# Three small reorderings in a two-block transformer kernel: dummy matmuls after the weight waits, low-half subtractions ahead of the attention copies, one weight split after the residual

## The diff under test

There are three edits. In `first_tiles` the dummy matmuls move from before the waits for the weights of the first tiles to behind them, and the start of the first tile ahead of them goes. At the end of `wout0` of layer 0, unit up+1 (the second `up0` tile) is split by ScalarE after the residual and not before its last part; VectorE makes the low half of up+1 no more in the residual but in the layer norm behind the low half of operand part 6, together with the one of up+2. In the attention loop of layer 0, VectorE makes the low halves one in each filler, and the low halves of the attention output (`mla_low`), ahead of the two value copies and not behind them. The number of splits and low halves is the same.

```diff
@@ first_tiles (TensorE)
             tiles = []
-            start_tile(F[names[0][0]])
-            keep_clock(F[names[0][0]], idle)
             for name, count in names:
...
                     start_tile(t)
+            keep_clock(tiles[0][0], idle)
             for k in range(KD):
                 ready(k)
@@ after the mixer of layer 0 (ScalarE)
             residual(f"wout{l}", l, 2, n, SQB, pl.last(f"mo{l}.7"),
                      {5: lambda: narrow(up1, 0), 6: lambda: narrow(up1 + 1, 0), 7: lambda: narrow(up1 + 2, 0)} if l else
-                     {m: (lambda m=m: [split(n_split[0]) for _ in range(1 + m // 7)]) for m in range(1, KD)})
+                     {m: lambda: split(n_split[0]) for m in range(1, KD)})
             if l:
                 narrow(up1 + 3, 0)
             else:
+                split(up + 1)
                 split(up + 2)
@@ attention loop (VectorE)
                 if name == "co" and q % 4 >= 2:
                     next(co)
                 if l == 0:
+                    lows(n_low[0])
                     ada_slot()
...
                 for name, q in fillers[u // 2]:
                     filler(name, q)
-                value(u)
-                value(u + 1)
-                if l == 0:
-                    lows(n_low[0] + len(fillers[u // 2]) - 1)
                 if l == 0 and u >= 22 and u % 4 == 2:
                     mla_low((u - 22) // 2)
                     mla_low((u - 22) // 2 + 1)
+                value(u)
+                value(u + 1)
@@ residual and layer norm (VectorE)
                 if l == 0 and m:
-                    lows(n_low[0] + m // 7)
+                    lows(n_low[0])
...
                     if l:
                         narrow(up1 + 3, 0)
                     else:
                         lows(n_low[0])
+                        lows(n_low[0])
```

## The program it belongs to

```python
def _attend(qn, qr, kn, kr, v):
    s = (jnp.einsum('bhqd,bhkd->bhqk', qn, kn, preferred_element_type=jnp.float32)
         + jnp.einsum('bhqd,bkd->bhqk', qr, kr, preferred_element_type=jnp.float32)) * MLA_SCALE
    pr = jax.nn.softmax(s, axis=-1)
    return jnp.einsum('bhqk,bhkd->bhqd', pr.astype(v.dtype), v)

def _merge_branches(pt, ys, p):
    g_a, g_b, g_c = jnp.split(jax.nn.sigmoid(pt[10]), 3, axis=-1)
    return (g_a * ys[0] + g_b * ys[1] + g_c * ys[2]) @ p['w_out']

def _conv_ffn(h, p):
    u = _depthwise_conv(h @ p['ffn_wup'], p['ffn_dw'], p['ffn_db'])
    g, v = jnp.split(u, 2, axis=-1)
    return (jax.nn.silu(g) * v) @ p['ffn_wdown']

def _trunk_layer(x, xc, mod, cmod, p, cos, sin, last):
    shift1, scale1, gate1, shift2, scale2, gate2 = [m[:, None, :] for m in jnp.split(mod, 6, axis=-1)]
    ...
    y, yc = _token_mixer(x * (1 + scale1) + shift1, xc * (1 + cscale1) + cshift1, p, cos, sin, last)
    x = _layer_norm(DN_ALPHA * x + gate1 * y, p['ln1_g'], p['ln1_b'])
    x = _layer_norm(DN_ALPHA * x + gate2 * _conv_ffn(x * (1 + scale2) + shift2, p), p['ln2_g'], p['ln2_b'])
    ...
```

## The kernel as it stood

| what | value |
|---|---|
| time, median of 3 runs | 3122.41 us (3120.17 to 3122.6) |
| the profiled execution's own time | 3120.17 us |
| its span | 3118.4 us |
| TensorE (PE) matmul busy | 2954.2 us, 95% |
| VectorE (DVE) busy | 1752.2 us, 56% |
| ScalarE (ACT) busy | 1207.1 us, 39% |
| granted TensorE clock, mean | 0.981 |
| chain that ended last | PE 77%, DVE 11%, ACT 5%, issue 4%, DMA 2% |

### Profiler output for the unedited kernel

How to read it: one execution, slowest core, us unless ns; L and a number is a source line. 1 busy time by engine, 2 the same in 40 slices (tenths; PEclk the granted TensorE clock), 3 DMA queues, 4 the chain that set the end, 5 groups by cost and what they waited for, 6 DMA issues and landing times.

```text
span 3118.4 us, 41783 instructions
## 1 busy us (share of the span) xinstructions
PE 2954.2 (95%) x16861; PEld 2334.1 (75%) x16861; DVE 1752.2 (56%) x2957; ACT 1207.1 (39%) x1973; POOL 275.4 (9%) x148
## 2 busy tenths in 40 slices
PE   7998899999999899999999999999999998999998
PEld 3666554446777688785888857889997998897997
DVE  4148867754434777634277953179643554545554
ACT  2033421144443533324043043177545444434444
POOL 2000000000000000000000000000030442320442
PEclk8999999999999999999999999999999999989999
DMA  7223324423335223232232432355642564422662
GB/s 243 81 68 95 95 68 135 135 80 112 123 111 173 68 95 101 90 93 69 81 81 82 135 98 81 124 165 174 190 149 82 164 183 127 136 88 78 176 178 94
DMA packets 419618, 366.64 MB, mean 118 GB/s; under 512 B 20261, under 2 KB 392582, under 8 KB 419172
## 3 DMA queue, kind: packets, MB, share of 16 engines
q1 hardware_dynamic: 416928, 359.11, 37.2%
q0 software_dynamic: 1472, 4.47, 0.4%
q10 hardware_dynamic: 1028, 0.39, 0.1%
HBM read 360.80 MB, written 3.15 MB: 117 GB/s over the span
## 4 chain that ended last, share of the span: by engine, by line
PE 77%; DVE 11%; ACT 5%; issue 4%; DMA 2%; POOL 0%; SPq 0%; POOLq 0%; DVEq 0%; ACTq 0%
PE banks L1129 9%; PE banks L875 7%; PE banks L969 6%; PE banks L1001 6%; PE banks L1003 5%; PE banks L1002 5%; PE banks L992 4%; PE banks L1391 3%; DVE conv_out L2642 3%; PE banks L887 2%; PE banks L889 2%; PE banks L888 2%; PE banks L1382 2%; ACT narrow_hi L1641 1%; PE banks L1092 1%
## 5 line engine op out<-in xcount | busy, mean ns | idle before, releaser
L2432 DVE TENSOR_TENSOR narrow_lo<-wring,narrow_hi 128x1024 fp32r<-128x1024 f32 (+1 forms) x212 | 268.9, 1271 | 379.3 <-ACT narrow_hi L1641 378.9
L1001 PE MATMUL banks<-operand_narrow,narrow_hi 128*128 128x256 f32 x1312 | 388.7, 296 | 24.7 <-POOL narrow_lo L845 9.9
L1641 ACT ACTIVATE narrow_hi<-wring 128x1024 fp32r<-128x1024 f32 (+2 forms) x312 | 309.0, 998 | 225.5 <-PE banks L1003 140.3
L845 POOL TENSOR_TENSOR narrow_lo<-wring,narrow_hi 128x1024 fp32r<-128x1024 f32 x100 | 251.3, 2516 | 1422.0 <-ACT narrow_hi L1641 1422.0
L1003 PE MATMUL banks<-operand_narrow,narrow_lo 128*128 128x256 f32 x1312 | 372.7, 284 | 0.0
L1002 PE MATMUL banks<-operand_narrow,narrow_hi 128*128 128x256 f32 x1312 | 372.7, 284 | 0.0
L2642 DVE SCALAR_TENSOR_TENSOR conv_out<-conv_in,vectors,conv_out 128x512 f32<-128x512 f32 (+1 forms) x464 | 286.7, 618 | 15.3
L1001 PEld LDWEIGHTS banks<-operand_narrow,narrow_hi 128*128 128x128 f32 x1312 | 252.9, 193 | 37.9 <-POOL narrow_lo L845 12.9
L1002 PEld LDWEIGHTS banks<-operand_narrow,narrow_hi 128*128 128x128 f32 x1312 | 253.0, 193 | 1.9 <-issue 0.2
L1003 PEld LDWEIGHTS banks<-operand_narrow,narrow_lo 128*128 128x128 f32 x1312 | 252.9, 193 | 0.0
L1382 PE MATMUL banks<-operand_a,wring 128*128 128x512 f32 (+1 forms) x512 | 172.6, 490 | 6.1 <-DVE conv_in L2660 6.1
(11 more groups left out here) (431 smaller groups left out, 6109.4 us busy)
## 6 DMA issues: line engine op xcount, KB each, us to landing
wring<-in_w_in_dram SPq DMA_DIRECT2D x52, 1024.0 KB, 5.3
wring<-in_w_ada_dram SPq DMA_DIRECT2D x48, 1024.0 KB, 5.3
wring<-in_ffn_wup_dram SPq DMA_DIRECT2D x44, 1024.0 KB, 5.1
wring<-in_w_ff_in_dram SPq DMA_DIRECT2D x32, 1024.0 KB, 5.4
wring<-in_w_ff_out_dram SPq DMA_DIRECT2D x32, 1024.0 KB, 5.6
wring<-in_ffn_wdown_dram SPq DMA_DIRECT2D x32, 704.0 KB, 4.4
wring<-in_w_in_dram SPq DMA_DIRECT2D x36, 512.0 KB, 4.8
wring<-in_w_in_dil_dram SPq DMA_DIRECT2D x18, 1024.0 KB, 5.0
```

The source lines that it names most:

```text
L845: pool.tensor_tensor(NL[:, v % 4, 0:kn, :], w, NH[:, v % 4, 0:kn, :].bitcast(F32), ALU.subtract).then_inc(ev("narrow_lo_pool"), 1)
L1001: pe.matmul(out, wh, a[:, 0:SEQ], start=first, stop=False)
L1641: act.activation(dst, src, f, **kw).then_inc(*inc)
L2432: tt(NL[:, v % 4, 0:kn, :], w, NH[:, v % 4, 0:kn, :].bitcast(F32), ALU.subtract).then_inc(ev("narrow_lo"), 1)
```

## Forecast, written ahead of the run

The prediction took TensorE to bound nearly all of the kernel. It added 15 us at the first up0 tiles and 13 us in the attention loop to 3122, making 3150 us, and predicted 3149 us, range 3134 to 3159.

## Timing with the edit

Slower: a run takes 1.3% more time than it did.

| | before | changed |
|---|---|---|
| median | 3122.51 us (3120.17 to 3125.68, 4 runs) | 3164.15 us (3161.44 to 3164.73, 4 runs) |
| ratio, 95% interval | | 1.0131 [1.0113, 1.0148] |
| the profiled execution's own time | 3120.17 us | 3165.07 us |

A forecast was written before the change was run, and what follows sets the result against it.

The forecast's parts named there:

- The bound: Both places of the change: TensorE is close to full there, so what stops it is lost.
- The first `up0` tiles: First two up0 tiles: low half ends at 1073.9 us, then dummies and 48 products run exposed; dense tiles start 15 us later.
- The attention loop: Value copies in 16 pairs: they slip behind low halves that wait for the split, some 13 us in all.
- the one near 782 us: Attention-loop pair: split ends at 781.9 us, low half at 783.1, so the copy slips 0.7 us from 782.46.
- the one near 878 us: Attention-loop pair: low half ends at 882.1 us, copy slips 3.2 us from 878.89, with about 0.3 us of slack.
- the sum over the other pairs: Attention loop: not given separately; all 16 pairs together were estimated at some 13 us.
- the subtractions for the attention output: Attention loop: two subtractions of 0.7 us, added in two of the 16 pairs, within the 13 us.
- The start of layer 1: First tile of layer 1: the prediction names no cost here.
- The sum: Whole kernel: 3122 + 15 + 13 = 3150 us, given as 3149; slower 0.95, same 0.03, faster 0.02.

## Afterwards

### Why the forecast had the direction right and the size too small

The kernel got 41.6 us slower (3122.51 to 3164.15 us, ratio 1.0131 [1.0113, 1.0148]) because two of its three edits put a piece that TensorE soon needs behind later work of VectorE, and the third puts dummy matmuls, which had run in idle time, behind a wait, where nothing hides them. The start of the same matmul in both traces shows where: 18.0 us in the attention loop, 16.3 us at the first two `up0` tiles, 6.3 us at the start of layer 1. The forecast had named the first two, at 13 and 15 us, and left the third out.

**The bound.** That TensorE limits both places and that a stop there is never made good was right. Between the first `up0` tiles and the end of the feed-forward part, 350 us, the lag changed by 0.0 us. In three traces of other variants it fell by 1.4 to 1.5 us there: in them the granted clock stays at 1.00 where in the kernel before it falls near 1309 us (0.83 from 1305 to 1315 us). That is no slack of the program.

**The first `up0` tiles, forecast 15 us, measured 16.3.** The forecast was that the low half of the second tile would end at 1073.9 us on the clock of the old trace, that six dummy matmuls (12 records) would then take 6.2 to 6.8 us and the 48 products 11.0. The low half ended at 1073.9, the dummies took 7.3 us to the first product and the 48 products 11.6. Added up, the forecast's terms end at 1091.1 to 1091.7 us, where it wrote 1091.5 to 1092, so they give 14 to 15 us; the dummies and the products, each at most 1.1 us longer than said, make the rest. That the dummies would start at the low clock was said, and the changed kernel's windows show it (stretch, its length, busy us of PE, PEld, DVE, ACT, POOL with counts, PEclk, DMA share, GB/s):

```profile
1073.50:1096.00 22.50, 0.00 (x0) 0.00 (x0) 17.22 (x26) 19.95 (x33) 0.00 (x0) 0.50 0.00 0
1096.00:1104.00 8.00, 7.51 (x13) 3.33 (x13) 2.01 (x5) 0.83 (x2) 0.00 (x0) 0.66 0.40 131
1104.00:1115.50 11.50, 11.50 (x50) 9.14 (x49) 0.00 (x0) 0.56 (x2) 0.00 (x0) 1.00 0.00 1
```

While TensorE was idle its granted clock stood at 0.50, which is 1.2 of 2.4 GHz; it came back while the dummies ran (0.66 over their 8 us) and was 1.00 for the products. The Trainium skill says the same in "TensorE: Matmul & The Clock Gate", Part 1: the throttled state is the default, and activity releases it; the three rows agree.

Both edits share this loss. With the late low half alone, the dummies still hidden in the layer norm, the stretch lost 10.8 us; with the dummies moved alone, nothing. Together they lose 5.5 us more, because the dummies, 7.3 us, stand in the open, and give back only 1.8 us by raising the clock for the products (11.6 us instead of 13.4).

**The attention loop, forecast 13 us, measured 18.0.** The loop runs in 16 pairs, each with two value copies ahead of the next transpositions. The mechanism was the forecast one: VectorE copies the values out of PSUM behind a low half that itself waits for ScalarE's split, and TensorE's next transposition needs that bank. TensorE's wait for these copies rose from 3.5 us to 21.3 us, and with this reordering alone the same 18.0 us were lost. The two pairs that the forecast worked out from rows came out as said: 0.7 us in the one near 782 us, and in the one near 878 us 3.2 us of slip less 0.3 of slack, measured 2.92 us of wait. What was mis-sized is the sum over the other pairs, which was estimated and not worked out from rows: beside the pair near 878 us some 10 us were left, and they cost 15. Nine of the pairs cost 0.7 to 1.5 us each, and one gave 1.2 us back, as it had waited before as well. Two terms were missing or too small. A dip of the granted clock, which the forecast did not have, cost 1.7 us in one pair. And the subtractions for the attention output stand ahead of the copies in three places, not in two: with these left behind the copies, and the dips of the clock taken out of both traces, the loop lost 12.8 us and not 16.4, so they cost 3.6 us. The weights' low halves make the other 12.8. The dearest pair, near 922 us in the old trace, cost 3.4 us: the attention output's low halves come ahead of its copies too, and ScalarE reaches its split only after a weight load:

```profile
942.13 1.06 ACT L1640 ACTIVATE branch_w_hi<-wring 128x1024 fp32r<-128x1024 f32 x1 [1.83 <-DMA wring<-in_w_in_dram]
943.29 1.23 DVE L2443 TENSOR_TENSOR branch_w_lo<-wring,branch_w_hi 128x1024 fp32r<-128x1024 f32 x1 [6.09 <-ACT branch_w_hi L1640]
944.43 1.29 DVE L2836 TENSOR_TENSOR mla_out_lo<-mla_qn,mla_out_hi 128x512 fp32r<-128x512 f32 x2
945.63 0.48 DVE L2832 COPY mla_qn<-banks 128x128 f32<-128x128 f32 x2
946.07 1.07 PE L1159 MATMUL banks<-consts,probs 128*128 128x128 f32 x8 [3.52 <-DVE mla_qn L2832]
```

A chain of a load, a split, a low half and two more subtractions now stands ahead of two copies that take 0.48 us. Of the 3.5 us that TensorE waits there, 1.2 are owed to the two subtractions: without them ahead of the copies it waits 2.4.

**The start of layer 1, forecast nothing, measured 6.3 us.** This is the step that failed most plainly. The forecast treated the move of the dummies only where the late low half is, but the same function starts layer 1, where it waits for weight loads and not for low halves. In the old trace the load lands at 1443.8 us and the first product starts at 1444.1, released by its operand, so the lateness of the load could not be seen in the waits; the dummies ran from 1438.4 to 1442.8 inside both waits. Behind the load they stand in the open: with this move alone TensorE waited 5.22 us for the load, the dummies took 6.9 us, at a granted clock of 0.62 between 1443 and 1450 us, where they had taken 4.5, and 6.4 us were lost by the traces (3130.8 us against 3124.02 by the medians). With the dummies put back in the changed kernel, the other two edits kept, this loss is 0.

**The sum.** The three edits alone (the move of the dummies, the late second `up0` tile, the order in the loop) cost 6.8, 12.2 and 17.5 us by their medians, 36.4 together; the 5 us that lack to 41.6 fit the meeting of the dummies and the late low half at `up0`, 5.5 us by the traces. The intervals of the medians are 3 to 5 us to either side, so it is the traces that size the terms. The forecast of 13 + 15 us, added up to 3150 us and given as 3149, lacked 5 us in the loop, 1.3 at `up0` and the whole 6.3 at layer 1.

### What to carry to other kernels

When filler work moves across a wait, look at every caller: a filler placed ahead of the waits runs in time that is lost anyway, behind them it is added to the path, and a load that lands 0.3 us before its use leaves no trace in the waits until something is put behind it. On an engine that reaches a short copy only after what stands ahead of it, as VectorE does in these rows, work with slack does not belong ahead of a copy that frees a bank: the copy inherits every wait of what stands in front of it. Where a slip repeats in many pairs, work it out from rows for more than two of them, above all for those in which the producer waits for a load.

### What the runs showed that was not expected

Once in the attention loop the granted clock of the changed kernel dips:

```profile
830.00:836.00 6.00, 5.53 (x14) 2.19 (x15) 0.92 (x3) 0.66 (x2) 0.00 (x0) 0.72 0.00 0
```

TensorE had just been held up for about 1 us by a copy. The lag of the matmuls grows by 1.7 us between 831.8 and 835.5 us, on top of that wait. With the dummies put back, this pair costs 1.1 us and not 2.8, and a later pair, near 878 us in the old trace, 4.6 and not 2.9, with the granted clock at 0.72 from 892 to 898 us of that run: the added cost moved by four pairs between two kernels with the same loop. With the loop reordered alone the dip stands in the first of these places; with the weights' low halves alone ahead of the copies there are two dips. Nor does it need the reordering: with the late second `up0` tile alone, the old order in the loop, the clock falls to 0.75 from 954 to 960 us, behind a wait of 1.8 us, and the lag grows by 1.7 us. In the kernel before and with the dummies moved alone there is none in this stretch. What decides where it falls stays open.
